# A ring of ten weight slots of 1024 columns in place of six of 2048, in an eight-core decoder trunk

## The edit

A slot is half as wide and there are ten: 20 KB in a partition in place of 24. Each I, O and PG step has a load of its own (1024 columns), a U step two (first the up half, then the gate half, the order in which they are read), a D step two of 768 and 640 columns, so 928 loads in place of 464. `held` is gone. The weights lie in memory in the new order. The semaphore of the D steps counts three times for an output. The weights of G are still loaded after 6 I steps. PE_SEQ, ACT_SEQ and DVE_SEQ are new strings with the same letters in other places (of each only a line is shown).

```diff
-WSLOT = 2048
+WSLOT = 1024
-NW = 6
+NW = 10
...
-GN = [2048] * 38 + [1408] * 16 + [2048] * 5
+DN_AT = [0, 6, 11, 17, 22]
+GN = [1024] * 76 + [768, 640, 768, 640] * 8 + [1024] * 8 + [2048]
...
 PE_SEQ = """
-DtSDqDzSNDtDPNtDzSDDXDhNPXhXDhrDDOOOOOOOOggfggggppppggppppUUUUUUUUUUUUUUUUUUUUUUDDDDDDDDDzDDDDDDDggppppggggppp
+DtSDqDzSNDtDPtDNzSDXDXhPDhNXDhrDDOOOOOOOgOgfggggppppggppppUUUUUUUUUUUUUUUUUUUUUUDDDDDDDzDDDDDDDDDgpggpppgggppp
...
-    if kind == "I" and s % 2 == 0:
-        return [G_IN(s // 2)]
-    if kind == "O" and s % 2 == 0:
-        return [G_OUT(s // 2)]
+    if kind == "I":
+        return [G_IN(s)]
+    if kind == "O":
+        return [G_OUT(s)]
     if kind == "U":
-        return [G_UP(s)]
+        return [G_UP(s, 0), G_UP(s, 1)]
     if kind == "D":
-        return [G_DN(s // 2, s % 2)]
-    if kind == "PG" and s % 2 == 0:
-        return [G_PG(s // 2)]
+        return [G_DN(s // 2, 2 * (s % 2)), G_DN(s // 2, 2 * (s % 2) + 1)]
+    if kind == "PG":
+        return [G_PG(s)]
...
-            return s_mg, MGI[t, "I", 2 * g + 1]
+            return s_mg, MGI[t, "I", g]
...
-            return s_fg, FGI[t, "U", 2 * (g - 16) + 1]
+            return s_fg, FGI[t, "U", g - 32]
...
-            w = weights(t, G_IN(p // 2)) if p % 2 == 0 else held(t, G_IN(p // 2))
-            wv = w[:, 0:2048].rearrange("p (k n) -> p k n", k=8)
-            c0 = 128 * (p % 2)
+            wv = weights(t, G_IN(p))[:, 0:1024].rearrange("p (k n) -> p k n", k=8)
...
-            w = weights(t, G_UP(j))
             for a, half in enumerate((1, 0)):
-                wv = w[:, 1024 * half:1024 * half + 1024].rearrange("p (k n) -> p k n", k=8)
+                wv = weights(t, G_UP(j, a))[:, 0:1024].rearrange("p (k n) -> p k n", k=8)
...
-            for k in range(11):
-                j = 11 * hf + k
-                if n == 0:
-                    e.wait_ge(s_a, FC * t + j + 1)
-                i_ = mm(bank[b][:], wv[:, k, :], a_buf[:, j, :], j == 0, j == FC - 1)
-            i_.then_inc(s_fg if hf == 1 else s_dnh, 1)
+            for q in (2 * hf, 2 * hf + 1):
+                lo, hi = DN_AT[q], DN_AT[q + 1]
+                wv = weights(t, G_DN(n, q))[:, 0:128 * (hi - lo)].rearrange("p (k n) -> p k n", k=hi - lo)
+                for j in range(lo, hi):
+                    if n == 0:
+                        e.wait_ge(s_a, FC * t + j + 1)
+                    i_ = mm(bank[b][:], wv[:, j - lo, :], a_buf[:, j, :], j == 0, j == FC - 1)
+                i_.then_inc(s_fg if q == 3 else s_dnh, 1)
...
-            if t % NT == 0 and g == G_IN(2):
+            if t % NT == 0 and g == G_IN(5):
                 gate_weights(l)
```

More of the change, by code:

```diff
@@ L34, with G_IN, G_OUT, G_UP @@
 NPAR = _off
[L37 to L42, removed]
-GN = [2048] * 38 + [1408] * 16 + [2048] * 5
+def G_IN(p): return p
+def G_OUT(n): return 24 + n
+def G_UP(j, a): return 32 + 2 * j + a
+def G_DN(n, q): return 76 + 4 * n + q
+def G_PG(n): return 108 + n
+G_PP = 116
+DN_AT = [0, 6, 11, 17, 22]
+GN = [1024] * 76 + [768, 640, 768, 640] * 8 + [1024] * 8 + [2048]
 GOFF = [sum(GN[:g]) for g in range(len(GN) + 1)]
@@ L85 @@
+VUVUVUVUVUVUVyyyyVyyyzHHHHHHHHpypppyyppyyppyyyz
 """
 DVE_SEQ = """
[L87 to L90, removed]
@@ L335, in w_read @@
         t, g = STREAM[qi]
-        if g < 12:
-            return s_mg, MGI[t, "I", 2 * g + 1]
-        if g < 16:
-            return s_mg, MGI[t, "O", 2 * (g - 12) + 1]
-        if g < 38:
-            return s_fg, FGI[t, "U", 2 * (g - 16) + 1]
[L342 to L345, removed]
+        if g < 24:
+            return s_mg, MGI[t, "I", g]
+        if g < 32:
+            return s_mg, MGI[t, "O", g - 24]
+        if g < 76:
+            return s_fg, FGI[t, "U", g - 32]
+        if g < 108:
+            n, q = (g - 76) // 4, (g - 76) % 4
+            return (s_fg, FGI[t, "D", n]) if q == 3 else (s_dnh, 3 * (KC * t + n) + q + 1)
+        return s_fg, FGI[t, "PG", g - 108]
     def ev(t, n):
@@ L487, in O @@
         def O(t, n):
-            w = weights(t, G_OUT(n // 2)) if n % 2 == 0 else held(t, G_OUT(n // 2))
-            wv = w[:, 0:2048].rearrange("p (k n) -> p k n", k=8)
+            wv = weights(t, G_OUT(n))[:, 0:1024].rearrange("p (k n) -> p k n", k=8)
             pst = take(MBANK[t, "O", n], s_xw, 8 * t + n + 1)
@@ L1173, in rows @@
         return w.reshape(-1, 128, w.shape[1]).transpose(1, 0, 2).reshape(128, -1)
-    out = [rows(np.concatenate([w_in[:, 128 * n:128 * n + 128] for n in IO[2 * g:2 * g + 2]], axis=1)) for g in range(12)]
-    out += [rows(w_out[:, 256 * g:256 * g + 256]) for g in range(4)]
-    out += [np.concatenate([rows(w_up[:, h * DFF + 128 * j:h * DFF + 128 * j + 128]) for h in range(2)], axis=1)
-            for j in range(FC)]
-    out += [rows(w_dn[1408 * hf:1408 * hf + 1408, 128 * n:128 * n + 128]) for n in range(KC) for hf in range(2)]
-    out += [rows(w_pg[:, 256 * g:256 * g + 256]) for g in range(4)]
+    out = [rows(w_in[:, 128 * n:128 * n + 128]) for n in IO]
+    out += [rows(w_out[:, 128 * n:128 * n + 128]) for n in range(KC)]
+    out += [rows(w_up[:, h * DFF + 128 * j:h * DFF + 128 * j + 128]) for j in range(FC) for h in (1, 0)]
+    out += [rows(w_dn[128 * DN_AT[q]:128 * DN_AT[q + 1], 128 * n:128 * n + 128]) for n in range(KC) for q in range(4)]
+    out += [rows(w_pg[:, 128 * n:128 * n + 128]) for n in range(KC)]
     out += [rows(w_pp)]
```

63 lines of the change are left out of this document (31 added, 32 removed).

## What the kernel has to compute

```python
for i in range(DEPTH):                       # 2 layers, x is (8, 2048, 1024), float32
    h = rmsnorm(x, norm_mix_gain[i])
    z = h @ w_in[i]                          # 1024 x 3072
    a_u, a_gate, b_q, b_f, b_v, b_g, c_b, c_c, c_v = jnp.split(z, PROJ_SPLITS, axis=-1)
    y_a = rglru_group(a_u, a_gate, ...)      # conv of 4, gated linear recurrence
    y_b = hgrn2_group(b_q, b_f, b_v, b_g, lower_bound[i], g_b)   # chunks of 64
    y_c = shortconv_group(c_b, c_c, c_v, sc_conv_w[i], g_c)
    y = jnp.concatenate([y_a, y_b, y_c], axis=-1).astype(dt)
    x = x + y @ w_out[i]                     # 1024 x 1024
    x = x + conv_ffn(rmsnorm(x, norm_ffn_gain[i]), ffn_w_up[i], ffn_conv_w[i], ffn_w_down[i])
                                             # up 1024 x 5632, conv of 3, silu gate, down 2816 x 1024
    gate = jax.nn.sigmoid((x @ ple_w_gate[i]).astype(jnp.float32))      # 1024 x 1024
    x = x + (gate * (p[i] @ ple_w_proj[i]).astype(jnp.float32)).astype(dt)   # 256 x 1024
return rmsnorm(x, final_norm_gain)
```

## The kernel as it stood

| | |
|---|---|
| three runs, median | 1724.76 us (1724.57 to 1726.42) |
| the profiled execution | 1723.56 us |
| its span, slowest core | 1722.2 us |
| spans of the 8 cores | 1700.7, 1719.4, 1722.2, 1704.3, 1699.6, 1718.5, 1700.9, 1720.5 us |
| TensorE busy, core 2 | 94% |
| the queue of the weights, share of the 16 DMA engines | 82.8% |
| loads into the ring | 336 of 512 KB, 128 of 352 KB |

### Profiler output for the unedited kernel

The page is one execution under the profiler, slowest core; times in us unless marked ns, Lnnn a source line. Parts: engine busy times, 40 slices in busy tenths (PEclk is TensorE's granted clock), DMA queues, the critical chain, the costliest instruction groups (busy, mean ns, idle before and its releaser), DMA issues.

```text
span 1722.2 us, 27493 instructions; the slowest of 8 cores (1699.6 to 1722.2 us)
## 1 busy us (share of the span) xinstructions
PE 1621.7 (94%) x8840; PEld 759.6 (44%) x9008; DVE 1275.1 (74%) x2231; ACT 1083.9 (63%) x2051; POOL 258.4 (15%) x486
## 2 busy tenths in 40 slices
PE   5879999999999999999998999999999999999996
PEld 2434444444444444444444444444444444444442
DVE  4475897577985879758895688948798388878944
ACT  3857685555765675655765578656676566855724
POOL 1001111111111111111111111111111111111110
PEclk9879999999999999999999999999999999999998
DMA  9938999978979997988969888888987978999985
GB/s 175 157 86 134 149 148 161 161 121 134 154 119 155 155 160 122 137 148 141 159 97 159 149 134 146 134 142 150 160 126 116 172 133 150 147 182 165 146 134 141
DMA packets 79881, 247.96 MB, mean 144 GB/s; under 512 B 8448, under 2 KB 11136, under 8 KB 79744
## 3 DMA queue, kind: packets, MB, share of 16 engines
q0 software_dynamic: 70432, 229.01, 82.8%
q1 hardware_dynamic: 9312, 17.18, 3.3%
HBM read 466.76 MB, written 8.39 MB: 276 GB/s over the span
## 4 chain that ended last, share of the span: by engine, by line
PE 70%; DMA 11%; DVE 9%; ACT 5%; issue 4%; POOL 0%; SPq 0%; DVEq 0%; ACTq 0%; POOLq 0%
PE ps_accF L362 33%; PE ps_accM L362 21%; PE ps_po L362 16%; DMA sb_wbf<-w 11%; DVE sb_fbuf L815 5%; ACT sb_fbuf L569 2%; ACT L569 1%; DVE sb_x_res L815 1%; DMA sb_x_res<-x 0%; DVE sb_a_buf L812 0%; ACT sb_hyM L569 0%; DVE sb_rI L812 0%; ACT sb_rA L569 0%; DVE sb_rU L982 0%; DVE sb_fbuf L819 0%
## 5 line engine op out<-in xcount | busy, mean ns | idle before, releaser
L815 DVE SCALAR_TENSOR_TENSOR sb_fbuf<-sb_fbuf,sb_par 128x512 bf16<-128x512 bf16 x704 | 481.7, 747 | 64.5 <-ACT sb_fbuf L569 64.1
L1076 POOL DMA_DIRECT2D sb_wbf<-w x464 | 247.2, 535 | 1417.6 <-PE ps_accM L362 601.3
L362 PE MATMUL ps_accF<-sb_a_buf,sb_wbf 128*128 128x512 bf16 x1864 | 435.8, 382 | 23.5 <-DMA sb_wbf<-w 9.1
L362 PE MATMUL ps_accM<-sb_hyM,sb_wbf 128*128 128x512 bf16 x1314 | 313.3, 385 | 15.1 <-DMA sb_wbf<-w 11.6
L362 PE MATMUL ps_po<-sb_hyF,sb_wbf 128*128 128x512 bf16 x1381 | 317.6, 380 | 6.0 <-DMA sb_wbf<-w 4.6
L362 PE MATMUL ps_accF<-sb_hyF,sb_wbf 128*128 128x512 bf16 x1378 | 315.7, 379 | 3.3 <-DMA sb_wbf<-w 1.8
L362 PEld LDWEIGHTS ps_accF<-sb_a_buf,sb_wbf 128*128 128x128 bf16 x1920 | 184.2, 98 | 247.2 <-issue 38.4
L362 PEld LDWEIGHTS ps_po<-sb_hyF,sb_wbf 128*128 128x128 bf16 x1408 | 137.8, 98 | 172.1 <-issue 8.5
L362 PEld LDWEIGHTS ps_accF<-sb_hyF,sb_wbf 128*128 128x128 bf16 x1408 | 137.0, 98 | 168.1 <-issue 6.1
L362 PEld LDWEIGHTS ps_accM<-sb_hyM,sb_wbf 128*128 128x128 bf16 x1344 | 131.9, 99 | 176.2 <-issue 27.7
L569 ACT ACTIVATE sb_fbuf<-ps_accF 128x512 bf16<-128x512 f32 x176 | 98.9, 592 | 84.2 <-PE ps_accF L362 83.8
(11 more groups left out here) (126 smaller groups left out, 1694.1 us busy)
## 6 DMA issues: line engine op xcount, KB each, us to landing
sb_wbf<-w POOLq DMA_DIRECT2D x336, 512.0 KB, 10.2
sb_wbf<-w POOLq DMA_DIRECT2D x128, 352.0 KB, 5.9
out<-sb_x_res SPq DMA_DIRECT2D x32, 256.0 KB, 7.8
sb_x_res<-x SPq DMA_DIRECT2D x3, 2048.0 KB, 18.5
sb_a_buf<-w POOLq DMA_DIRECT2D x8, 512.0 KB, 15.4
sb_x_res<-x SPq DMA_DIRECT2D x8, 256.0 KB, 7.6
sb_a_buf<-p POOLq DMA_DIRECT2D x8, 256.0 KB, 12.8
sb_wgt<-w_gates POOLq DMA_DIRECT2D x2, 192.0 KB, 12.3
```

Source lines behind the costliest of these rows:

```text
L362: return e.matmul(out, lhsT, rhs, start=start, stop=stop, skip_group_check=skip)
L815: return e.scalar_tensor_tensor(out=out, in0=in0, scalar=scalar, in1=in1, op0=op0, op1=op1)
L1076: e.dma_start(out=wbf[sl][:, 0:n], in_=src).then_inc(s_wld[sl], 16)
```

## Timing with the edit

The kernel now needs 0.62% less time.

| | before | after |
|---|---|---|
| median (5 runs each) | 1724.76 us | 1715.12 us |
| ratio | | 0.9938, 95% interval 0.9921 to 0.9954 |
| span of the slowest core | 1722.2 us (core 2) | 1714.1 us (core 6) |
| span of the fastest core | 1699.6 us (core 4) | 1701.2 us (core 1) |
| slowest core, up to the end of the last D step | 1685.4 us | 1668.0 us |

The ratio compares the means of the runs. It leaves out one of the five runs before, of 1779.82 us, which fell into a slower state of the chip in which cores of a die show a lower clock.

The account below looks back on a forecast made before the run. TensorE was taken as the bound, the slow core waiting for weights issued late. 9 + 4.5 + 1 - 0.7 - 1.5 - 0.5 = 11.8 us off 1722.2 gives 1710.4, or 1713.0 on the median's scale; range 1701 to 1731.

Parts of the forecast that it names:

- (a): Eleven TensorE waits on core 2 in mixed stretches, behind bursts of loads, 10.3 us in sum: 9 us to go.
- (b): Seven TensorE waits on core 2 in the gates' stretch, burst plus 768 KB queued, 9.4 us in sum: 4.5 to go.
- over half of the waits were to lie before 40 us: Sign of being right: slowest core's waits for sb_wbf fall from 28.0 to about 13 us, over half before 40 us.
- (c): TensorE's waits at the start, 5.28, 2.02 and 1.29 us up to 38.83: a gain of 1 us.
- The tail: Program end: only PG 0 now precedes pT and wpp, TensorE idles some 3 us; net cost 0 to 3, taken 0.7.
- the last 40 us over 3 us longer: Sign of being wrong, at the program's end: if it shows, the tail was mispriced.
- The packets: DMA engines: 66,816 more packets at 15 ns each (63 us per engine), costing 1.5 us on TensorE's path.
- 94% the 48 ns: Sign of packet cost: weight queue q0 at about 86% busy confirms 15 ns a packet, 94% confirms 48 ns.
- Nothing is lost in the median: Ring of weights: median time left for the queue ahead of a load is 14.1 us in place of 13.7.
- Nothing comes off: Rival: slow core is short of bandwidth, not lead, its waits only move: 1724 us, chance 0.20.
- The DMA engines become the bound: Rival: at 48 ns a packet, weight loads outlast TensorE's work: 1741.5 us; chance 0.18, shared with new orders waiting elsewhere.
- More comes off: Rival: all burst-related waits go, 19.7 us, and the new orders help by 4: 1703 us, chance 0.12.

Follow-up runs that it names:

- split_contig: The kernel before, each ring load issued as two DMAs, weights packed so that each half is one contiguous block of HBM: ratio 1.0061.
- ring_old_orders: The changed kernel with its ten-slot ring but the three orders of the kernel before: ratio 0.9920 to the kernel before.
- orders_old_ring: The kernel before, six slots and held pairs kept, with the three new orders of the changed kernel: ratio 1.0118.
- nw12: The changed kernel with twelve ring slots in place of ten (24 KB per partition): ratio 0.9904 to the kernel before.
- split_new: The changed kernel, each ring load issued as two DMAs of half the columns, both contiguous in HBM: ratio 1.0027 to the kernel before.
- wpp_own: The changed kernel with a 4 KB per partition buffer for PP's weights, loaded once per layer: ratio 0.9892 to the kernel before.

## Looking back

### Why the prediction came out, and where it was wrong

*The mechanism holds.* Pairs that are held make GpSimd wait and then issue bursts. Of the signs named in advance, the wait of 14 us is gone and the dark slices nearly so, and 12.9 us are off the waits of kinds (a) and (b) on core 2 where 13.5 were forecast. On the slowest core, from core 2 to core 6, the waits for the ring went from 28.0 to 12.7 us (forecast: about 13). The slow and the fast cores are 12.9 us apart, not 22.6. One sign missed: over half of the waits were to lie before 40 us, and core 6 has none there; 12.1 of its 12.7 us stand behind D 7. The start, kind (c), shows nothing either way: its waits are 1.6 to 8.6 us on the cores before and 0 to 7.3 after, so that the 1.3 that came off on core 2 are no proof of the 1 that was forecast. The cleanest comparison is split_contig with ring_old_orders: same orders and bytes, as many packets and issues, a different ring (24 KB in six slots against 20 KB in ten), and the ratio goes from 1.0061 to 0.9920, 24 us.

*The tail was the worst term.* "Net cost 0 to 3, I take 0.7". It costs 9.3 us on the core that sets the time, and its sign, "the last 40 us over 3 us longer", is there. I let TensorE idle "some 3 us" and then took most of it back by PG 2 and on. The idle time is 6.8 us, and nothing is taken back. From the load of p, PP 0 starts 3.7 us later than before (11.3 us against 7.6); from there to the last matmul it takes 4.8 more (23.3 against 18.5), of which 1.7 are PG 1's own work and 1.9 the lower clock behind the idle time, a term that the sum did not have; behind the last matmul it takes 0.9 more. Both parts of the change have a share: on the core that sets the time the tail is 36.8 us before, 41.8 with the orders alone, 45.4 with the ring alone, 46.1 with both. With the orders alone the four slow cores wait 3.0 to 4.4 us for wpp, about the 3 of the prediction.

The landing of wpp was taken for a constant, 7 us, as core 2 showed it. Other rows of the same trace said otherwise: 7.8 to 8.9 us in the tail of the four fast cores, and 15.7 in the median of the other seven tiles on core 2. In the three runs in which one of two neighbours comes to its tail 13 to 29 us after the other (before, orders_old_ring, split_contig) the second lands wpp in 6.6 to 7.8 us and the first, whose neighbour still loads weights, in 7.8 to 10.9; it holds in all twelve pairs. Cores 5 and 4 of orders_old_ring, first and second:
```profile
sb_a_buf<-w POOLq DMA_DIRECT2D x1, 512.0 KB, 10.9
```
```profile
sb_a_buf<-w POOLq DMA_DIRECT2D x1, 512.0 KB, 7.8
```
Now all cores reach their tail within 10 us of each other (1658.4 to 1668.0; before, up to 26 apart, 1659.5 to 1685.4), and every core lands wpp in 7.7 to 12.1 us beside a neighbour that loads too. So the late cores' tail was short before because their neighbours had finished loading. This fits all the rows, but no run tests it by itself.

*The packets were too cheap.* "I take 15 ns ... I put 1.5 us" on TensorE's path. In the old ring the same 66,816 packets, with their issues, cost 10.5 us, in the new ring twice as many cost 15. By an estimate from these two (half of 15, or 10.5, less 1.5) the term was mis-sized by 6 to 9 us. The sign, "94% the 48 ns", pointed to the dear end of the line in the busy share, but the rival built on it (1741.5 us) did not come: even 102.0% only cost 0.9%. The page's share can't be room used up, as it passes 100% and as one and the same packets give 89.1 to 95.3%. The Trainium skill's (DMA: Bandwidth & Descriptors, "Why small descriptors are slow") 3 cycles a packet made an estimate of 2.3% more DMA time; from before to split_contig the busy time went from 82.8% of 1722.2 us to 87.4% of 1732.2, 6% more, which is no more than the share of the same packets varies between runs.

*What paid for both.* The gain ahead of the last D was 17.4 us on the slowest core, though the sum had 12.5. Waits for the ring make up 15.2 of it (27.5 to 12.3), where the three kinds had 14.5; whatever the packets cost on TensorE's path is already in these waits. The costs of 2.0 us that the sum took off for packets and orders do not show; 2.2 us more came off instead, and no run says from where. On core 2 it was 24.5 (1685.4 to 1660.9), with 8754 and 8757 matmuls recorded (the windows view: from and to, length, then busy time of each engine, granted clock, DMA share, GB/s; before, then after)
```profile
0.00:1685.38 1685.38, 1599.61 (x8754) 751.04 (x8920) 1258.02 (x2206) 1066.70 (x2024) 255.56 (x481) 0.99 0.87 144
```
```profile
0.00:1660.88 1660.88, 1591.94 (x8757) 747.10 (x8920) 1261.27 (x2206) 1069.96 (x2027) 500.90 (x941) 0.99 0.97 146
```
16.8 us are idle time, of which 13.9 were waits for the ring. The other 7.7 are matmuls that ran faster (mean granted clock of the core 0.982 before, 0.986 after), and they are no effect of the change: on the six cores with all 8920 matmuls recorded TensorE was busy 1608.0 us in the mean up to there before and 1607.2 after. Core 2 had the lowest clock of the eight when it was profiled before.

*Depth.* "Nothing is lost in the median" may hold for the median, but the 4 KB cost some 5.9 us (nw12). The lead that counts is not the median one, it is the one behind D 7, while 768 KB pass.

*The rivals.* "Nothing comes off" falls with the dark slices and the waits, on the slow cores: over all eight the waits for the ring fell only from 16.2 to 11.2 us in the mean. "The DMA engines become the bound" falls with split_new. "More comes off" (1703) did not happen, but wpp_own shows that it was within reach: 0.9892 of 1724.76 is 1706.

### What to carry to other kernels

Where a ring is refilled in order, give each step a slot that only it reads: here a slot held over other steps turned all loads behind it into a burst, and the DMA engines went dark in between (102 to 117 us of 1400). Then look for the one transfer that can't start early and stands ahead of the ring's loads in the same queue, as here its bytes, not their order, set the waits that were left. Spend spare memory on starting that one early before spending it on depth: here 4 KB gave 0.46% as a buffer for wpp and 0.34% as two slots, intervals of some 0.15 to 0.25% each, so the two are not told apart. The first is clear of the change, the second only just. And when a slow core is mended, another sets the time: read the tail on the cores that end early too, where here wpp took longer to land all along.

### What had not been expected

- Reading each half of a row from every other 4 KB of HBM, in place of one block, cost 1% (1.0165 against 1.0061) with the same number of packets and bytes.
- With the old ring, of cores 0 and 1, 2 and 3, 4 and 5, 6 and 7 always one is 18 to 20 us slower than the other in the profiled execution before, and 19 to 25 in split_contig, though both have nearly as many dark slices. In the changed kernel the pairs are 2 to 8 us apart, in wpp_own 0.3 to 4. The Trainium skill (HBM Reference, "Specifications (TRN2)") has two cores share one memory's bandwidth; the landings of wpp beside a loading neighbour (7.8 to 10.9 us against 6.6 to 7.8) fit that, but why one of the two stays behind the other no run here shows.
- The busy share of one and the same 137,248 packets lies between 89.1 and 95.3%, and 102.0% is reached in a run that is 0.9% slower.
